# Expert down products of the 64-row chunk: high and low parts in one stationary operand, the two halves added on the way out

**Profiler page.** The page is one execution under the profiler, slowest core; times in us unless marked ns, Lnnn a source line. Parts: engine busy times, 40 slices in busy tenths (PEclk is TensorE's granted clock), DMA queues, the critical chain, the costliest instruction groups (busy, mean ns, idle before and its releaser), DMA issues.

```text
span 2491.3 us, 35051 instructions
## 1 busy us (share of the span) xinstructions
PE 2220.7 (89%) x14070; PEld 1970.6 (79%) x14070; DVE 1172.1 (47%) x1622; ACT 851.9 (34%) x1306; POOL 172.7 (7%) x248
## 2 busy tenths in 40 slices
PE   7998889799999979996687898996599999999990
PEld 5776667799999969995576676776599999999990
DVE  1344522433233245665788344003457566666564
ACT  0033411321122133332434132004355555555553
POOL 2011200000000000000233100000100000000001
PEclk9999999899999989997879898997799999999995
DMA  4236762832133012222445211203566766676765
GB/s 137 68 120 190 222 186 96 326 90 89 52 85 104 24 51 68 84 70 81 121 142 180 83 65 51 68 20 98 194 224 223 246 217 231 215 253 210 239 210 174
DMA packets 298953, 349.24 MB, mean 140 GB/s; under 512 B 10952, under 2 KB 253912, under 8 KB 298796
## 3 DMA queue, kind: packets, MB, share of 16 engines
q1 hardware_dynamic: 285574, 299.67, 38.4%
q0 software_dynamic: 12768, 47.49, 5.1%
q10 hardware_dynamic: 504, 0.60, 0.1%
HBM read 299.87 MB, written 47.85 MB: 140 GB/s over the span
## 4 chain that ended last, share of the span: by engine, by line
PE 82%; DVE 8%; ACT 4%; DMA 3%; issue 2%; POOL 1%; SPq 0%; POOLq 0%; DVEq 0%; ACTq 0%
PE ps L815 19%; PE ps L1066 17%; PE ps L1329 10%; PE ps L1311 9%; PE ps L1083 8%; PE ps L1313 6%; PE ps L1314 1%; DMA ring<-cs_rows 1%; PE ps L834 1%; PE ps L829 1%; PE ps L1151 1%; PE ps L917 1%; ACT xT L1388 1%; PE ps L1001 1%; PE ps L1254 1%
## 5 line engine op out<-in xcount | busy, mean ns | idle before, releaser
L815 PE MATMUL ps<-xT,ring 128*128 128x288 f32 (+1 forms) x1184 | 297.1, 414 | 12.3 <-issue 6.5
L815 PEld LDWEIGHTS ps<-xT,ring 128*128 128x128 f32 (+1 forms) x1184 | 225.9, 191 | 81.4 <-issue 9.0
L1311 PE MATMUL ps<-xgs,blk_hi 128*128 128x384 f32 x1232 | 245.8, 338 | 2.8 <-DVE xgs L2309 2.8
L1311 PEld LDWEIGHTS ps<-xgs,blk_hi 128*128 128x128 f32 x1232 | 220.6, 189 | 3.5 <-issue 3.0
L1997 DVE TENSOR_TENSOR fw_l<-ring,fw_h 128x1024 fp32r<-128x1024 f32 (+1 forms) x60 | 79.7, 1331 | 287.9 <-ACT fw_h L1527 287.9
L2304 DVE TENSOR_TENSOR blk_lo<-arena,blk_hi 128x2048 fp32r<-128x2048 f32 (+1 forms) x98 | 197.7, 2025 | 32.7 <-ACT blk_hi L1683 32.7
L1527 ACT ACTIVATE fw_h<-ring 128x1024 fp32r<-128x1024 f32 (+1 forms) x60 | 68.7, 1149 | 399.5 <-PE ps L1066 336.0
L1329 PE MATMUL ps<-blk_hi,hs 128*128 128x512 f32 x704 | 193.6, 393 | 0.0
L1313 PEld LDWEIGHTS ps<-xgs,blk_lo 128*128 128x128 f32 x1408 | 182.4, 192 | 0.0
L1313 PE MATMUL ps<-xgs,blk_lo 128*128 128x192 f32 x1408 | 182.3, 271 | 0.0
L1683 ACT ACTIVATE blk_hi<-arena 128x2048 fp32r<-128x2048 f32 (+1 forms) x98 | 165.7, 1703 | 32.6 <-DMA arena<-in_moe_w 32.5
(11 more groups left out here) (454 smaller groups left out, 3637.0 us busy)
## 6 DMA issues: line engine op xcount, KB each, us to landing
arena<-in_moe_w SPq DMA_DIRECT2D x76, 1024.0 KB, 5.4
ring<-in_moe_w SPq DMA_DIRECT2D x50, 1024.0 KB, 5.4
ring<-in_ssd_w_in SPq DMA_DIRECT2D x48, 512.0 KB, 4.7
ring<-in_ffn_w SPq DMA_DIRECT2D x44, 512.0 KB, 5.2
ring<-in_cache_k SPq DMA_DIRECT2D x64, 256.0 KB, 3.0
arena<-in_cache_v SPq DMA_DIRECT2D x48, 256.0 KB, 3.0
arena<-in_moe_w SPq DMA_DIRECT2D x24, 512.0 KB, 4.1
sorted_x<-ring POOLq DMA_DIRECT2D x1, 10752.0 KB, 33.0
```

The lines of the kernel that those rows point to most:

```text
L815: last = mmul(ps[0:M, bank + 2 * j + h, 0:HALF], slot[:, k, j * P:j * P + M], X[:, k0 + k, HALF * h:HALF * (h + 1)], start=(k0 + k == 0), ...
L1311: mmul(o[:, 0:2 * CAP], wh[:, k, :], xgs[:, k, :, :].rearrange("p u n -> p (u n)"), start=(k == 0), stop=False)
```

**Timings so far.**

- median of 3 runs: 2494.26 us (2490.69 to 2495.71)
- the profiled execution: 2493.13 us, of which the span of the trace is 2491.3 us
- PE busy in the span: 2220.7 us (89%)
- DVE, ACT busy: 1172.1 us (47%), 851.9 us (34%)
- the 8 rounds: first up matmul at 1772.1 us, last down matmul at 2434.4 us
- line 1329 (down) in the chain that ended last: 10% of the span

**Computes.**

```
def swiglu(x, w1, w3, w2):
    return (jax.nn.silu(x @ w1) * (x @ w3)) @ w2

def moe_swiglu(x, router, w1, w3, w2):
    logits = (x @ router).astype(F32)
    top_v, top_i = lax.top_k(logits, TOP_K)
    gates = jax.nn.softmax(top_v, axis=-1)
    out = jnp.zeros(x.shape, F32)
    for e in range(N_EXPERTS):
        g_e = jnp.sum(jnp.where(top_i == e, gates, 0.0), axis=-1)
        out = out + g_e[..., None] * swiglu(x, w1[e], w3[e], w2[e])
    return out.astype(x.dtype)
```

**Patch.** In `hs` the lo part is laid out in another order: for each tile hi of rows 0 to 191 (192 columns), then lo of rows 128 to 191 (64 columns), then lo of rows 0 to 127 (128 columns). Hi and lo of the 64-row chunk are so neighbours, columns 128 to 255, and make one stationary operand. For u = 1 it is multiplied with wh and with wl: rows 0 to 63 of banks 6 and 7 accumulate hi·wh + hi·wl, rows 64 to 127 accumulate lo·wh + lo·wl. `hidden_lo` writes the lo part with two subtractions, of 64 and of 128 columns. At the end of a round ACT first copies rows 64 to 127 of banks 6, 7 to `y_low` (in the memory of `gate_w`), with a new semaphore `y_low_ok`, then banks 4, 5 as before; DVE, in place of its copy, waits for `y_low_ok` and adds rows 0 to 63 of the banks and `y_low` into `y_s`. The 64 zeroed columns behind `hs` and their memset go.

```diff
-        hs = split_at("hs", 13312, 2 * FET * CAP + 64)
+        hs = split_at("hs", 13312, 2 * FET * CAP)
...
+        y_low = gate_w[:].rearrange("p g t n -> p (g t n)")
...
-                for u in range(2):
-                    h0 = 2 * CAP * f + P * u
-                    for x, w, q in ((h0, wh, 0), (h0, wl, 1), (h0 + CAP, wh, 2)):
-                        for g in range(2):
-                            last = mmul(ps[:, 4 + 2 * u + g, :], hs[:, x:x + P], w[:, 512 * g:512 * g + 512],
-                                        start=(f == 0 and q == 0), stop=(f == FET - 1 and q == 2))
+                for u, x, w, q in ((0, 0, wh, 0), (0, 0, wl, 1), (0, 2 * P, wh, 2), (1, P, wh, 0), (1, P, wl, 2)):
+                    for g in range(2):
+                        last = mmul(ps[:, 4 + 2 * u + g, :], hs[:, 2 * CAP * f + x:2 * CAP * f + x + P], w[:, 512 * g:512 * g + 512],
+                                    start=(f == 0 and q == 0), stop=(f == FET - 1 and q == 2))
...
                 act.wait_ge(dn_mm, FET * (r + 1))
+                f(y_low[0:NS].rearrange("p (g n) -> p g n", g=2), ps[NS:P, 6:8, :], ACT.Copy).then_inc(y_low_ok, 1)
                 act.wait_ge(y_free, r + 1)
...
-            dve.memset(hs[:, 2 * FET * CAP:].bitcast(F32), 0.0)
...
-                tt(hs[:, h0 + CAP:h0 + 2 * CAP], e_m[:, v % 2, :], hs[:, h0:h0 + CAP].bitcast(F32), ALU.subtract).then_inc(h_ok, 1)
+                tt(hs[:, h0 + CAP:h0 + 2 * P], e_m[:, v % 2, P:CAP], hs[:, h0 + P:h0 + CAP].bitcast(F32), ALU.subtract)
+                tt(hs[:, h0 + 2 * P:h0 + 2 * CAP], e_m[:, v % 2, 0:P], hs[:, h0:h0 + P].bitcast(F32), ALU.subtract).then_inc(h_ok, 1)
...
                 dve.wait_ge(y_free, r + 1)
-                cp(y_s[0:NS, 1, :].rearrange("p (g n) -> p g n", g=2), ps[0:NS, 6:8, :]).then_inc(y_up_d, 1)
+                dve.wait_ge(y_low_ok, r + 1)
+                y2 = lambda v: v[0:NS].rearrange("p (g n) -> p g n", g=2)
+                tt(y2(y_s[:, 1, :]), ps[0:NS, 6:8, :], y2(y_low), ALU.add).then_inc(y_up_d, 1)
```

More of the change, by code:

```diff
@@ L372, in build @@
         up_mm, up_free, lc_ok, si_ok, hm_ok, hh_ok, h_ok = [sem(n) for n in ("up_mm", "up_free", "lc_ok", "si_ok", "hm_ok", "hh_ok", "h_ok")]
-        dn_mm, y_up_a, y_up_d, y_out, y_free = [sem(n) for n in ("dn_mm", "y_up_a", "y_up_d", "y_out", "y_free")]
+        dn_mm, y_low_ok, y_up_a, y_up_d, y_out, y_free = [sem(n) for n in ("dn_mm", "y_low_ok", "y_up_a", "y_up_d", "y_out", "y_free")]
         y_in = [sem(f"y_in{c}") for c in range(5)]
```

**Outcome.** The kernel now needs 1.5% less time.

The changed kernel takes 2454.65 us in the median of 4 runs (2447.89 to 2457.29), the kernel before 2492.48 us in its 4 runs (2487.8 to 2495.71). The ratio is 0.985, with a 95% interval of 0.9833 to 0.9866: faster by 1.3 to 1.7%. 2455 us had been forecast. The profiled execution took 2452.2 us, its trace spans 2450.5 us, 40.8 us less than before. One run of this document, of the last experiment, took 4425.3 us where its three neighbours took 2448 to 2458, for a cause that is not known, and is left out of that experiment's median.

The account below looks back on a forecast made before the run. PE was taken to bound the rounds; -40.3 us for removed matmuls, +1.7 for the last round and -0.1 at the start gave -38.7, from a median of 2494.26 to 2455 us, range 2450 to 2465 for 8 in 10.

Parts of the forecast that it names:

- The bound and the price of a matmul: Down phase: PE sets the end; 176 matmuls removed at 226.7 or 233.3 ns each, 5.04 us a round, -40.3 us.
- DVE in the up phase: Split subtraction delays DVE's next operation by 0.06 us, taken as 0.1; about 1 us a round, covered by idle time.
- the sum: Whole kernel: -40.3 + 1.7 - 0.1 = -38.7 us.
- The cover of block 13: DVE has block 13 ready before PE's down tile 2; 0.7 us of cover stay, of 1.7; cost 0.
- Loads: Weight loads in the rounds keep up with faster releases at 244 GB/s; cost 0.
- Hand-over: Between rounds: ACT free 2.7 us and DVE 2.9 us after the down phase, under cover; cost 0 in seven rounds.
- the two covers: Hand-over between rounds: 2 us at ACT and another 2 us at the bank before PE stops at up tile 2.
- the prediction's slower rival: Hand-over: late ACT stops PE before up tile 2, the clock may fall, over 1 us more each time; 2502 us; 2%.
- The last round: End of the last round: POOL's store waits for DVE, done 2.94 us after dn_mm instead of 1.22; +1.7 us once.
- The start: Before PE's first up matmul: the 0.11 us memset goes, -0.1 us.
- all cases faster than before: Whole kernel: forecast, thin covers, cheap matmuls and loads as bound, together given a chance of 0.96.

Follow-up runs that it names:

- the last experiment: Changed kernel with ACT's two round-end copies ahead of block 3 and POOL's first store not waiting for DVE's add: 2454.11 us, median of three runs.
- the third experiment: Changed kernel with two idle 768-column additions on DVE just ahead of block 13 in the last up tile: 2461.44 us (4 runs).
- The fourth experiment: Changed kernel with seven idle copies on ACT between the y_low copy and the copy of banks 4 and 5: 2485.57 us, median of 10 runs.
- the repeat: The changed kernel itself, unaltered, run once more on the same chip as the version with swapped slots and shifts: 2454.38 us (5 runs).

**Why the prediction was right.**

**The bound and the price of a matmul.** Right, and this carried the forecast. 5.04 us a round was computed from the two paces and 5.04 measured (82.58 - 77.54), 40.3 us against 40.46 in all. The mean duration of 393 ns would have given 69 us. Of the 40.46, 0.14 is scatter of the first round. The 131 ns of the Trainium skill (page "TensorE: Matmul & The Clock Gate", section "Back-to-back issue gap") does not hold in this kernel: removing 176 matmuls took away 230 ns for each, at a granted clock of 1.00.

**DVE in the up phase.** 0.06 us more to the next operation had been computed and 0.07 was measured; the 0.1 I took went into the cover, not into the sum. The cover of block 13, forecast at 0.7 us, is 0.74, and the third experiment showed where it ends.

**Loads.** Nothing waits for them on PE; the last round's stores do, as said below. 244 GB/s in a round had been worked out, the window has 243.

**Hand-over.** ACT free 2.7 us after the end of the down phase and DVE 2.9 had been computed. Measured from the end of PE's last matmul in the last round, ACT is free after 2.63 and DVE after 2.94 us (2.79 and 3.09 in the round whose hand-over is shown above). No round pays for it. The fourth experiment found the two covers in series, 1.90 and 1.95 us, as added up from the trace, but the price of going beyond them was mis-sized in my expectation for want of the clock (24 to 26 us expected, 31 measured by the medians and 33.8 by the traces); the prediction's slower rival had named that term.

**The last round.** Half right. POOL's store begins 3.71 us after PE's last matmul instead of 2.03, 1.68 us later, and +1.7 had been put down. But the stretch behind the last matmul grew by only 0.43 us in this trace (0.73 in the repeat; the other versions with an unchanged end lie at +0.24 to +1.31). The step took a fixed duration from issue to landing. The stores in fact wait for the loads of blocks 4 and 5 to run out: their first packet starts 5.29 us after PE's end instead of 4.87, 0.42 later, and the rest of DVE's and ACT's delay is hidden behind these loads. In this trace the term was priced 1.3 us too high, which is nearly all of the difference between the sum and the traces.

**The start.** Wrong in a small way: -0.1 us for the memset was not there. DVE's four subtractions of the input end at 1771.90 before and 1771.09 after, and PE's first up matmul comes 0.23 us later both times. The memset's end had been taken for the releaser since it stood 0.15 us ahead of PE; what takes the 0.23 us is open.

**Total.** The span shrank by 40.8 us, with 0.8 from stages that the change does not touch; without these 40.0, against 38.7 forecast. By the medians it is 37.8. That the median after lies 0.4 us from the forecast of 2455 is in part luck: the sum was 1.3 us short of the traces, and the median of before, from which it was counted, moved from 2494.26 to 2492.48 us with one more run. The chances of all cases faster than before add up to 0.97, not 0.96.

**What to carry to other kernels.**

Price a removed matmul by the distance to the next one in the timeline, not by its duration, and check by a window that PE is full at the full clock; then the saving is a count times that distance. A stationary operand that is half empty is a place to put a second product, and the price is one copy and one addition where the result leaves PSUM. List the covers that such a change uses up, in microseconds and by name: here 0.7 us at one block and 1.9 + 1.95 us at the hand-over, and going beyond the latter cost more than the stop itself. For a store at the end, ask also which loads are still under way when it is issued.

**What the runs showed of the hardware.**

A 512-column matmul streams at 227 ns when its streamed operand lies in the memory called `arena` and at 233 ns when it lies in `ring`; swapping them moved the slow pace, shifting both by 32 bytes did not. Eight stops of PE of 0.89 us left the granted clock at 1.00, one of 2.27 us too; six stops of 2.34 to 2.54 us were each followed by matmuls at half the clock, 1.7 to 1.9 us lost beside the stop itself. And stores issued 2.1 to 3.8 us after PE's end, while 1 MB loads of another queue kept the DMA engines busy, moved their first packet at 5.2 to 5.4 us in the nine traces with ten matmuls a tile, whatever the issue; with no load under way it was 1.12 us after the issue.
